# A hybrid two-layer block on one core: half of the second layer's gated merge placed inside its recurrence and its attention

**Profiler page.** One profiled execution on the slowest core, in us unless ns is written; L12 is line 12 of the kernel. 1 busy time (PEld: TensorE's weight loads), 2 busy tenths in 40 slices (PEclk: granted clock), 3 DMA queues, 4 the chain that ended last, 5 costly groups with the idle time before them and its releaser, 6 DMA issues.

```text
span 2514.1 us, 27547 instructions
## 1 busy us (share of the span) xinstructions
PE 2117.8 (84%) x10741; PEld 1214.8 (48%) x10741; DVE 642.2 (26%) x1490; ACT 361.1 (14%) x879; POOL 388.3 (15%) x325
## 2 busy tenths in 40 slices
PE   5998789999988988888888868779987878888885
PEld 2444454444453444444444446447855544544443
DVE  2265431111144111111111135532123111111111
ACT  1111220000010111111111121121101111111111
POOL 0000000000005122222222200000003222222232
PEclk9999899999979999889999979758997999989998
DMA  9123852221422799999999743102453999999995
GB/s 324 51 100 127 325 193 92 84 84 39 150 84 105 263 378 368 354 367 348 365 362 367 269 167 131 42 1 93 159 197 144 360 397 377 379 386 382 382 389 188
DMA packets 198717, 589.08 MB, mean 234 GB/s; under 512 B 29146, under 2 KB 36144, under 8 KB 197948
## 3 DMA queue, kind: packets, MB, share of 16 engines
q1 hardware_dynamic: 162720, 531.92, 55.0%
q0 software_dynamic: 33120, 45.16, 7.3%
q10 hardware_dynamic: 2748, 10.23, 1.0%
HBM read 580.54 MB, written 46.07 MB: 249 GB/s over the span
## 4 chain that ended last, share of the span: by engine, by line
PE 57%; DMA 30%; DVE 7%; issue 2%; SPq 2%; ACT 1%; POOL 0%; POOLq 0%; DVEq 0%
DMA ring<-in_moe_w 26%; PE bank L929 13%; PE bank L697 8%; PE bank L1046 6%; PE bank L1041 5%; PE bank L960 3%; PE bank L933 3%; PE bank L1069 3%; PE bank L627 2%; PE bank L1064 2%; DMA ring<-in_w_mod 2%; PE bank L1033 1%; SPq L516 1%; PE bank L1007 1%; PE bank L897 1%
## 5 line engine op out<-in xcount | busy, mean ns | idle before, releaser
L1046 PE MATMUL bank<-ring,B 128*64 128x256 f32 x3488 | 471.0, 431 | 161.9 <-DMA ring<-in_moe_w 161.1
L1046 PEld LDWEIGHTS bank<-ring,B 128*64 128x64 f32 x3488 | 273.8, 155 | 335.3 <-DMA ring<-in_moe_w 182.8
L929 PE MATMUL bank<-hT,ring 128*128 128x512 f32 (+1 forms) x1024 | 345.6, 491 | 9.2 <-DVE A L1575 9.2
L2148 POOL DMA_INDIRECT f_rows<-A x128 | 202.8, 1584 | 813.0 <-DMA f_rows<-A 485.6
L929 PEld LDWEIGHTS bank<-hT,ring 128*128 128x128 f32 x1024 | 196.7, 192 | 146.8 <-issue 133.1
L1718 DVE TENSOR_TENSOR B<-bank,B 128x128 f32<-128x128 f32 (+1 forms) x128 | 39.9, 312 | 792.1 <-ACT B L2046 792.1
L697 PE MATMUL bank<-hT,ring 128*128 128x512 f32 (+1 forms) x608 | 221.8, 518 | 2.3 <-DVE hT L1228 1.2
L1069 PE MATMUL bank<-ring,B 128*64 128x256 f32 x1744 | 212.2, 385 | 1.0 <-ACT B L2054 1.0
L697 PEld LDWEIGHTS bank<-hT,ring 128*128 128x128 f32 x608 | 115.3, 191 | 104.1 <-issue 95.9
L1041 PE MATMUL bank<-ring,B 128*128 128x512 f32 x304 | 137.7, 607 | 17.1 <-DMA ring<-in_moe_w 16.0
L1069 PEld LDWEIGHTS bank<-ring,B 128*64 128x64 f32 x1744 | 115.7, 136 | 61.5 <-ACT B L2054 1.3
(11 more groups left out here) (300 smaller groups left out, 1773.3 us busy)
## 6 DMA issues: line engine op xcount, KB each, us to landing
ring<-in_moe_w SPq DMA_DIRECT2D x384, 1024.0 KB
ring<-in_w_mod SPq DMA_DIRECT2D x16, 3072.0 KB
ring<-in_w_gate SPq DMA_DIRECT2D x16, 2048.0 KB
ring<-in_w_in SPq DMA_DIRECT2D x4, 3072.0 KB
ring<-in_w_branch SPq DMA_DIRECT2D x16, 512.0 KB
ring<-in_w_out SPq DMA_DIRECT2D x4, 2048.0 KB
ring<-in_moe_ws SPq DMA_DIRECT2D x6, 1024.0 KB
ring<-in_w_in SPq DMA_DIRECT2D x2, 2752.0 KB
```

The source lines that it names most:

```text
L929: last = mm(bank[c % 2][:, 0:size], wg[:, k, c * P:(c + 1) * P], hT[:, k, 0:size], start=(k == 0), stop=(k == KD - 1))
L1046: last = mm(bank[2][64 * j:64 * j + 64, 0:256].rearrange("p (i f) -> p i f", i=2), xT[:, at:at + 64], w13[:, :, k, j * P:(j + 1) * P], sta ...
L2148: pool.indirect_dma_start(out=rows_of(f_rows[acc], layer, form), out_offset=bass.IndirectOffsetOnAxis(ap=rows, axis=0), in_=ysb[:, slot, 0 ...
```

**Old kernel.**

| what | before |
|---|---|
| median of 3 runs | 2518.19 us (2517.84 to 2519.66) |
| the profiled execution's own time | 2515.92 us |
| its span in the trace | 2514.1 us |
| mean granted TensorE clock | 0.912 |
| TensorE busy in the span | 84% |
| VectorE, ScalarE, GpSimd busy | 26%, 14%, 15% |
| chain that ended last | PE 57%, DMA 30%, DVE 7% |

**Task.**

```python
def gated_merge(h, ys, w_gate, b_gate, w_branch, w_out):
    acc = None
    for i, y in enumerate(ys):
        term = jax.nn.sigmoid(h @ w_gate[i] + b_gate[i]) * (y @ w_branch[i])
        acc = term if acc is None else acc + term
    return acc @ w_out

def hybrid_layer(x, ctx, c, c_ctx, ang, emit_ctx, lp):
    ...
    hx = rms_norm(x, lp['g_mix']) * (1 + sc1) + sh1
    px = hx @ lp['w_in']
    ...
    y_ml, yc_ml = mlstm_branch(ml_x, ml_c, lp['ml_gate_bias'], lp['ml_head_gain'], emit_ctx)
    ...
    y_mla = attend_blocks(q_l, k_all, v_all).reshape(bsz, t_len, BRANCH_W)
    y_pool = pool_mix(pool_x, lp['pool_w'], lp['pool_scale'])
    y_conv = short_conv_mix(u_x, b_x, c_x, lp['conv_w'], lp['conv_b'])
    x = x + gt1 * gated_merge(hx, (y_ml, y_mla, y_pool, y_conv), *merge_w)
    ...
    f = moe_ffn(tokens, ...)
```

**Modification.** Sixteen of the 32 merge chunks of layer 1, those of pooling and convolution, are computed earlier: one in each of the 8 recurrent steps and one in each of the 8 attention pairs, each split into two parts. `EARLY_MERGE = (0, 4)` counts weight units (4 chunks each), so layer 0 has none. The early gates use a tanh with halved bias in place of the sigmoid, sigmoid(x) = 0.5 (1 + tanh(x/2)), and VectorE applies the rest. In the recurrence one bank (7) holds both products of a chunk; in attention banks 0 and 1 alternate. In both layers the first 8 chunks are written to `accT` and not added to it, so the memset is gone, and the waits between chunks are on one chunk further back. `accT` of layer 1 moves to the fourth ring slot, which is then held until the output projection is over.

```diff
+MERGE = (tuple(range(8)), (4, 5, 6, 7, 0, 1, 2, 3))
+EARLY_MERGE = (0, 4)
...
-    return (of(0, U_MOD, EARLY_MOD) + of(0, U_IN, 4) + later + of(0, U_GATE, UNITS - U_GATE)
-            + of(1, U_IN, UNITS - U_IN))
+    def rest(layer):
+        return [layer * UNITS + U_GATE + j for j in MERGE[layer]] + of(layer, U_OUT, UNITS - U_OUT)
+
+    return of(0, U_MOD, EARLY_MOD) + of(0, U_IN, 4) + later + rest(0) + of(1, U_IN, 4) + rest(1)
...
-            given[held[LATENT]] = given[n - U_EXP + U_GATE]
+            given[held[LATENT]] = given[n - U_EXP + (U_OUT + 1 if EARLY_MERGE[n // UNITS] else U_GATE)]
...
-        qT_a = lat[:, 0:2048].rearrange("p (h t) -> p h t", h=4)
-        kT_a = lat[:, 2048:4096].rearrange("p (h t) -> p h t", h=4)
-        v_a = lat[:, 4096:5120].rearrange("p (t h e) -> p t h e", t=4, h=4)
+        qT_l = [lat[:, 0:512 * n].rearrange("p (h t) -> p h t", h=4) for n in TOUT]
+        kT_l = [lat[:, 512 * n:512 * n + 2048].rearrange("p (h t) -> p h t", h=4) for n in TOUT]
+        v_l = [lat[:, 512 * n + 2048:512 * n + 3072].rearrange("p (t h e) -> p t h e", t=4, h=4) for n in TOUT]
...
-        accT = A[:, 0:4096].rearrange("p (k t) -> p k t", k=KD)
+        accT = (A[:, 0:4096].rearrange("p (k t) -> p k t", k=KD), lat[:, 4096:6144].rearrange("p (k t) -> p k t", k=KD))
...
-                    return mbr_p.at(layer, 4 * (u - U_GATE + 1))
+                    return mbr_p.at(layer, 4 * (MERGE[layer].index(u - U_GATE) + 1))
...
+                    if EARLY_MERGE[m[1]]:
+                        sp.wait_ge(*o_p.at(m[1], 2 * TOUT[m[1]]))
...
-                for u in range(8):
+                for u in MERGE[layer]:
...
                             later_modulation(e - 1, 0, 4)
+                        else:
+                            early_merge(layer, 2 * s + d, 0)
                         pe.wait_ge(*p_ok.at(layer, e))
...
                         st += 1
+                        if not emits(layer, s):
+                            early_merge(layer, 2 * s + d, 0)
                         pe.wait_ge(*kw_ok.at(layer, st))
...
                         later_modulation(8 + n // 3, n % 3 * 3, min(n % 3 * 3 + 3, KD))
+                    if layer == 1:
+                        early_merge(layer, 8 + n, 0)
                     pe.wait_ge(*at_ok.at(layer, n + 1))
...
                     for i, kt in enumerate(tiles):
-                        last = mm(bank[7][:, h * 64:(h + 1) * 64], paT[:, n % 2, i * P:(i + 1) * P], v_a[:, kt, h, :],
+                        last = mm(bank[7][:, h * 64:(h + 1) * 64], paT[:, n % 2, i * P:(i + 1) * P], v_l[layer][:, kt, h, :],
                                   start=(i == 0), stop=(i == len(tiles) - 1))
                     last.then_inc(aav_p.sem, 1)
+                    if layer == 1:
+                        early_merge(layer, 8 + n, 1)
                     if h == HEADS - 1:
...
+            def gate_weights(layer, pos):
+
+                n = layer * UNITS + U_GATE + MERGE[layer][pos]
+                wg = w_slot(n)[:, 0:4096].rearrange("p (k c) -> p k c", k=KD)
+                wb = w_slot(n)[:, 4096:5120].rearrange("p (k c) -> p k c", k=2)
+                return n, wg, wb
+
+            def early_merge(layer, chunk, part):
+
+                pos, c = chunk // 4, chunk % 4
+                n, wg, wb = gate_weights(layer, pos)
+                size = TOUT[layer] * P
+                b = bank[early_bank(chunk)]
+                if part == 0:
+                    if c == 0:
+                        w_need(n)
+                    if chunk >= 1 and chunk != 8:
+                        pe.wait_ge(*mprod_ok.at(layer, chunk if chunk < 8 else max(chunk - 1, 8)))
+                    for k in range(4):
+                        mm(b[:, 0:size], wg[:, k, c * P:(c + 1) * P], hT[:, k, 0:size], start=(k == 0), stop=False)
+                else:
+                    for k in range(4, KD):
+                        last = mm(b[:, 0:size], wg[:, k, c * P:(c + 1) * P], hT[:, k, 0:size],
+                                  start=False, stop=(k == KD - 1))
+                    last.then_inc(mgate_p.sem, 1)
+                    for k in range(2):
+                        last = mm(b[:, size:2 * size], wb[:, k, c * P:(c + 1) * P],
+                                  Y[:, MERGE[layer][pos] // 2 * 2 + k, 0:size], start=(k == 0), stop=(k == 1))
+                    last.then_inc(mbr_p.sem, 1)
+
...
-                base = layer * UNITS + U_GATE
...
+                first = EARLY_MERGE[layer]
...
-                pe.wait_ge(*macc_ok.at(layer, 1))
-                for j in range(8):
-                    n = base + j
+                for pos in range(first, 8):
+                    n, wg, wb = gate_weights(layer, pos)
...
-                    wg = w_slot(n)[:, 0:4096].rearrange("p (k c) -> p k c", k=KD)
-                    wb = w_slot(n)[:, 4096:5120].rearrange("p (k c) -> p k c", k=2)
...
-                        pe.wait_ge(*macc_ok.at(layer, max(4 * j + c, 1)))
+                        if 4 * pos + c >= 2:
+                            pe.wait_ge(*macc_ok.at(layer, 4 * pos + c - 1))
...
-                            last = mm(bank[2 + c % 2][:, 0:size], wb[:, k, c * P:(c + 1) * P], Y[:, j // 2 * 2 + k, 0:size],
-                                      start=(k == 0), stop=(k == 1))
+                            last = mm(bank[2 + c % 2][:, 0:size], wb[:, k, c * P:(c + 1) * P],
+                                      Y[:, MERGE[layer][pos] // 2 * 2 + k, 0:size], start=(k == 0), stop=(k == 1))
...
-                        if j == 0 and c == 1:
+                        if pos == first and c == 1:
...
+            half_bias = par[:, 1, R_BGATE + 16:R_BGATE + 32]
+            v.tensor_scalar(half_bias, half_bias, 0.5, None, ALU.mult)
...
                     col = slice(4 * d, 4 * d + 4)
+                    if layer == 1 and n >= 1:
+                        early_product(layer, n - 1)
                     if emits(layer, s):
...
+                if layer == 1:
+                    early_product(layer, 7)
...
                         turned(n - 1)
+                    if layer == 1 and n >= 2:
+                        early_product(layer, 8 + n - 2)
+                if layer == 1:
+                    early_product(layer, 8 + len(pairs) - 1)
+
+            def early_product(layer, n):
+
+                size = TOUT[layer] * P
+                k = MERGE[layer][n // 4] % 2 * 4 + n % 4
+                sg, acc = sg_m[:, n % 2, 0:size], accT[layer][:, k, 0:size]
+                dve.wait_ge(*mgate_a.at(layer, n + 1))
+                told(v.scalar_tensor_tensor(out=sg, in0=sg, scalar=1.0, in1=bank[early_bank(n)][:, size:2 * size],
+                                            op0=ALU.add, op1=ALU.mult), mprod_ok, layer, n + 1)
+                if n < 8:
+                    told(v.tensor_scalar(acc, sg, 0.5, None, ALU.mult), macc_ok, layer, n + 1)
+                else:
+                    told(v.scalar_tensor_tensor(out=acc, in0=sg, scalar=0.5, in1=acc, op0=ALU.mult, op1=ALU.add),
+                         macc_ok, layer, n + 1)
...
                 dve.wait_ge(*ya_p.at(layer, TOUT[layer]))
-                told(v.memset(accT, 0.0), macc_ok, layer, 1)
-                for n in range(32):
-                    k, slot = (n // 4 % 2) * 4 + n % 4, n % 2
+                for n in range(4 * EARLY_MERGE[layer], 32):
+                    k, slot = MERGE[layer][n // 4] % 2 * 4 + n % 4, n % 2
                     dve.wait_ge(*mgate_a.at(layer, n + 1))
                     dve.wait_ge(*mbr_p.at(layer, n + 1))
-                    sg = sg_m[:, slot, 0:size]
+                    sg, acc = sg_m[:, slot, 0:size], accT[layer][:, k, 0:size]
                     told(v.tensor_tensor(sg, bank[2 + slot][:, 0:size], sg, ALU.mult), mprod_ok, layer, n + 1)
-                    told(v.tensor_tensor(accT[:, k, 0:size], accT[:, k, 0:size], sg, ALU.add), macc_ok, layer, n + 2)
+                    if n < 8:
+                        told(v.tensor_copy(acc, sg), macc_ok, layer, n + 1)
+                    else:
+                        told(v.tensor_tensor(acc, acc, sg, ALU.add), macc_ok, layer, n + 1)
...
                 weights_of(*todo[0])
+                if layer == 1:
+                    for n in range(4):
+                        early_gate(layer, n)
                 for e in range(len(todo)):
...
+                    else:
+                        early_gate(layer, 4 + e)
...
                         later_modulation(7 + n // 3)
+                    if layer == 1 and n >= 1:
+                        early_gate(layer, 8 + n - 1)
                     if h == 0 and t >= 1:
                         turn_out(layer, t - 1)
+                if layer == 1:
+                    early_gate(layer, 8 + len(pairs) - 1)
                 turn_out(layer, tiles - 1)
...
+            def gate_bias(layer, n):
+
+                at = R_BGATE + MERGE[layer][n // 4] * 4 + n % 4
+                return par[:, layer, at:at + 1]
+
```

(37 more changed lines are left out.)

**Forecast.** From layer 1's recurrence through its merge, TensorE was taken as the resource, though not well used. Terms -69 + 7 + 22 - 8 = -48 us, taken as -45 for a half-clock start, gave 2473 us, range 2458 to 2492.

**Effect.** Change in run time: -1.6%.

| | before | after |
|---|---|---|
| median | 2518.02 us (2515.30 to 2519.66, 4 runs) | 2477.70 us (2470.47 to 2479.27, 4 runs) |
| ratio | | 0.9836, 95% interval 0.9819 to 0.9853 |
| profiled execution's own time | 2515.92 us | 2477.45 us |
| its span in the trace | 2514.1 us | 2475.6 us |
| mean granted clock | 0.912 | 0.925 |

What follows compares the result with a forecast made beforehand.

Steps and rivals of the forecast that it cites:

- The merge: Layer 1 merge: sixteen chunks of 4.31 us of dense TensorE at full clock leave it, minus 69 us.
- The attention: Layer 1 attention: denser stream restores clock 1.00, a pair with a chunk takes near 6.8 us, plus 7 for eight.
- The recurrence: Layer 1 recurrence: plus 3 to 5 us on each of the first four steps, 1 to 2 on emitting ones, plus 22.
- The single bank: Recurrence: one bank serves both products, so each chunk waits for the gate and product of the one before; no separate size.
- The memset: Memset of 3.48 us lies on the chain; TensorE idled 9.2 us for it over both layers, so minus 8 us.
- A start at half clock: Some of the start will run at half clock, so the sum of -48 us was taken as -45.
- The experts shift whole: Experts behind the merge begin when routing ends and should shift whole; no separate size.
- The other side: Clock stays at half, chunks cost 8.6 us, recurrence and attention grow more than the merge loses: about 2530 us; slower 0.02.

Runs made afterwards that it cites:

- product_ahead: The whole change, but in the four emitting steps VectorE takes the early gate's product ahead of the division and state update; 2473.45 us, ratio 0.9821 to the kernel before.

**Why the prediction was right.**

The forecast was 2473 us with a range of 2458 to 2492, and 2477.7 us were measured. The main cause of the 40.3 us gained is that eight of the merge's chunks now run inside the attention of layer 1. TensorE stood there at a granted clock of 0.50 for 47.1 us; with one chunk in each of the eight pairs the clock went to 0.94 and the stage to 57.2 us, while the merge lost 36.3 us. With these eight chunks alone the kernel took 2486.1 us, against 2511.3 us with none early (the memset gone, the fourth ring slot held as in the change). Eight more in the recurrence bring 7 to 8 us, the memset 9 us.

By its terms the forecast was -69 for the merge, +7 for the attention, +22 for the recurrence and -8 for the memset, -48 in all, with 3 us allowed for a start at half clock. Measured were -71.0, +9.5, +27.8 and -8.9, together -42.6. So the two stages that took the chunks grew by 8.3 us more than forecast, and the merge and the memset gave 2.9 us more.

- **The merge.** Sixteen chunks of 4.31 us should leave it, 69 us. It went from 141.6 to 70.6 us, minus 71.0. The 2 us more are the first chunk, whose gate products took 5.6 us at a granted clock of 0.65 and now take 3.7 at 1.00. Right.
- **The attention.** It was to grow by 7 us, from pairs of 5.9 us to pairs of 6.8, since the denser stream would bring the clock back and halve the old work. A pair's own work went from 4.65 to 2.14 us. The stage grew by 9.5 us, from 47.1 to 56.6 us; the pairs stand 6.5 us apart once the clock is up, and the first ones are slower. With the early chunks taken out of the recurrence the attention still ran at 0.94, and with them in the recurrence but not in the attention it stood at 0.50 and 47.1 us. So in these runs the clock there followed what stands in the stage itself. The step is right, the size 2.5 us short.
- **The recurrence, the term that was mis-sized.** It was put at plus 22 us: 3 to 5 us on each of the first four steps and 1 to 2 on the last four, which emit output. It grew by 27.8 us. The first four steps went from 9.5 to 24.4 us, 3.7 each, as forecast. The rest, the four emitting steps and what follows them, went from 36.9 to 49.8 us, so 3.2 per step, twice what was forecast. Much of it was a reason that was not seen: VectorE took the product of a chunk behind the division and the state update of its step, 3.8 us after the gate was ready. TensorE waited 2 us for it in two of these steps, and part one of the next chunk then ran at or near half clock (0.54 and 0.50 granted), 3.5 and 3.8 us for 1.7. With the product moved ahead in VectorE's order, and nothing else, the recurrence fell to 68.4 us. With the first chunks on two banks and the keys ahead of the product as well, it fell to 62.7 us and the kernel to 2467.5 us.
- **The single bank.** It was named as what chains a chunk to the one before. With two banks alone the recurrence fell only from 74.2 to 71.9 us, since the keys of the next step still stood behind the product on VectorE (TensorE waited 0.16 to 0.52 us for them in these steps). The bank was one of two waits in a row, and with it gone the other showed.
- **The memset.** Minus 8 us over both layers; without it and with no chunk moved the kernel is 8.9 us faster (ratio 0.9965, interval 0.9947 to 0.9983, so 4 to 13 us), the later release of the fourth slot included. Right.
- **A start at half clock.** An allowance of 3 us was made for it. The second half of the first chunk's gate products took 3.41 us at a granted clock of 0.50, where the later ones of the first four steps took 1.73 (1.00 granted in the second step), so it exists; its sum was not measured by itself.
- **The experts shift whole.** Nearly: of 42.2 us won at the router 39.0 arrived at the first expert. The last scatter of the routing table took 5.61 us in place of 2.14, with a load of expert weights issued 0.6 us after it in place of 1.9. The chunks are not the cause: in the kernel with none early, but the memset gone and the fourth slot held as in the change, the scatter took 5.86 us with the load 0.8 us behind it, and the first expert began 1.24 us earlier though the output projection had begun 4.95 us earlier. That the load delays the scatter fits all eight traces, but no run moved the load by itself. Through the expert loads, with a DMA share of 0.99 from 1900.86 to 2424.82 us, the lead stayed: 40.0 us at the last load.
- **The other side.** It needed a clock that stays at half while the chunks stand in the two stages. It was 0.84 and 0.95 there. The 2530 us put to it do not follow from its own terms: sixteen chunks at 8.6 us are 138 us; the idle time of TensorE in the two stages could hide 27 us of it at most, and 77 us are gained elsewhere, which gives near 2550 us (an estimate from these rows). The tanh gate also brought no loads of tables (`ACT_TABLE_LOAD`, 1.28 us each) between the exponentials: in the attention, where each pair has one exponential and one tanh, none stands between the load before the first exponential at 1678.57 and the load of the merge at 1736.65, and none in the recurrence before that of the square root at its end, at 1671.87.

**What to carry to other kernels.**

In this kernel a stage of short dependent products cost twice, in its waits and in a clock at half: the attention before had TensorE idle for 8.8 of 47.6 us, without the memset, and a granted clock of 0.50. Independent dense work put between them took up the idle time here and, where the clock came back, part of the stage's busy time too: in the attention, with 0.94 granted, 36 us of work cost 10. Where new waits came with it, little was won: in the recurrence 35 us of work cost 28. Before choosing the place, read how much of a stage's time would remain if its own products ran at a granted clock of 1.00. When work is threaded into another chain, look in the program order of each engine for where its small follow-up operations land: a product whose gate is ready, but which stands behind 3.8 us of other VectorE work, held the bank and the next chunk here, and the part behind it took 3.53 us at a granted clock of 0.54.

**What the runs showed of the hardware that was not expected.**

- TensorE was busy most of the time and its granted clock stayed low: in the attention before, 38.78 of 51.27 us (of 47.6 without the memset) were busy, 12.70 of 15 us in its middle, at a granted clock of 0.50 throughout, and the repeated hole between a pair's products was 0.78 us; the same engine at 55.82 of 56.59 us busy had 0.95 in the attention after.
- A short hole went along with a lower clock: in the recurrence of the change a hole of 1.98 us, with short products before it, was followed by a part one of 3.53 us at 0.54; with the hole gone, in product_ahead, the same part took 1.99 us at 1.00. Not every hole did it: in the first steps, holes of 1.10 to 1.46 us were followed by part ones of 1.99 and 2.00 us at 1.00.
- The last scatter of the routing table took 2.14 us with a load of 3 MB issued 1.9 us after it, and 5.6 to 6.1 us in the seven traces where such a load was issued 0.5 to 0.8 us after it.
